# Gated two-branch mixer layer on eight cores: ln_g moved into the input stage, the spatial-mixing bias added by TensorE

**Profiler page.** The page is one execution under the profiler, slowest core; times in us unless marked ns, Lnnn a source line. Parts: engine busy times, 40 slices in busy tenths (PEclk is TensorE's granted clock), DMA queues, the critical chain, the costliest instruction groups (busy, mean ns, idle before and its releaser), DMA issues.

```text
span 665.1 us, 7521 instructions; the slowest of 8 cores (637.4 to 665.1 us)
## 1 busy us (share of the span) xinstructions
PE 517.6 (78%) x2498; PEld 244.4 (37%) x2498; DVE 472.4 (71%) x449; ACT 387.4 (58%) x384; POOL 76.2 (11%) x108
## 2 busy tenths in 40 slices
PE   0213999999877968977878968878978855999993
PEld 0212555543433433433433433433433322444441
DVE  1112799970399799599799599799599784586545
ACT  2213675526796795796796796786797760222211
POOL 3002142221001010011010010010000000000000
PEclk9999999999788888888888889888889986999997
DMA  8999993012312319513322313331200395367332
GB/s 156 175 203 257 209 206 34 0 17 51 37 16 27 62 18 135 77 16 32 57 26 22 56 16 33 56 32 17 47 1 0 96 237 175 87 224 220 135 127 95
DMA packets 55014, 57.98 MB, mean 87 GB/s; under 512 B 40128, under 2 KB 40128, under 8 KB 54976
## 3 DMA queue, kind: packets, MB, share of 16 engines
q0 software_dynamic: 43888, 22.29, 28.3%
q1 hardware_dynamic: 11088, 35.21, 15.8%
HBM read 67.71 MB, written 12.06 MB: 120 GB/s over the span
## 4 chain that ended last, share of the span: by engine, by line
PE 48%; DVE 19%; issue 12%; DMA 11%; ACT 7%; another core or an unknown queue 2%; DVEq 0%; POOL 0%; ACTq 0%; POOLq 0%
PE ps L748 17%; PE ps L792 15%; DVE xc L487 8%; PE ps L727 7%; DMA adaW<-ada_w 6%; PE ps L778 5%; DMA xmT<-w_out 5%; DVE ti L500 4%; ACT tr L369 3%; DVE ps L542 3%; PE ps L805 2%; DVE xcb L494 2%; ACT L348 1%; ACT ti L369 1%
## 5 line engine op out<-in xcount | busy, mean ns | idle before, releaser
L748 PE MATMUL ps<-xmT,wr 128*128 128x512 bf16 x768 | 200.1, 419 | 6.5 <-ACT tr L369 6.5
L748 PEld LDWEIGHTS ps<-xmT,wr 128*128 128x128 bf16 x768 | 80.6, 106 | 118.4 <-issue 46.8
L737 PE MATMUL ps<-xmT,wr 128*128 128x388 bf16 x384 | 77.1, 364 | 22.2 <-DVE V L549 22.2
L778 PE MATMUL ps<-xcb,wg 128*128 128x512 bf16 (+1 forms) x160 | 48.3, 405 | 37.4 <-DVE xcb L494 18.6
L487 DVE SCALAR_TENSOR_TENSOR xc<-ps,par,xc 128x770 f32<-128x770 f32 x72 | 72.0, 1017 | 5.4 <-DVE xc L487 0.5
L537 DVE TENSOR_TENSOR gub<-gub,sp 128x1024 f32<-128x1024 f32 x16 | 19.5, 1222 | 63.6 <-ACT sp L348 63.6
L241 POOL DMA_DIRECT2D wr<-w_in x32 | 31.5, 984 | 278.1 <-PE ps L748 201.2
L792 PE MATMUL ps<-W,V 128*128 128x512 bf16 x256 | 61.1, 386 | 2.5 <-DVE V L549 2.3
L369 ACT ACTIVATE ti<-ps,der 128x1024 f32<-128x1024 f32 (+1 forms) x48 | 41.5, 899 | 33.6 <-PE ps L778 33.0
L737 PEld LDWEIGHTS ps<-xmT,wr 128*128 128x128 bf16 x384 | 40.2, 107 | 56.6 <-issue 36.4
L727 PE MATMUL ps<-W,xmT 128*128 128x512 bf16 x256 | 56.8, 379 | 1.1 <-DVE Bt L594 0.7
(11 more groups left out here) (90 smaller groups left out, 700.2 us busy)
## 6 DMA issues: line engine op xcount, KB each, us to landing
xin<-x SPq DMA_DIRECT2D x16, 512.0 KB, 11.5
wr<-w_in POOLq DMA_DIRECT2D x32, 256.0 KB, 4.5
out<-tr SPq DMA_DIRECT2D x16, 512.0 KB, 2.9
adaW<-ada_w POOLq DMA_DIRECT2D x3, 2048.0 KB, 37.8
gub<-x SPq DMA_DIRECT2D x8, 512.0 KB, 5.1
a<-x SPq DMA_DIRECT2D x8, 512.0 KB, 5.4
yspill<-ystg SPq DMA_DIRECT2D x6, 512.0 KB, 2.6
xmT<-yspill SPq DMA_DIRECT2D x5, 512.0 KB, 9.7
```

What stands on the lines that cost most here:

```text
L737: m = e.matmul(pslice(c + b * 512, 388), lhsT=wr[:, k * 128:(k + 1) * 128], rhs=xmT[:, k * XP + o:k * XP + o + 388], start=(k == 0), stop= ...
L748: m = e.matmul(pslice(c + b * 512, 512), lhsT=wr[:, slot * 1024 + k * 128:slot * 1024 + (k + 1) * 128], rhs=xmT[:, k * XP + o:k * XP + o + ...
L778: m = e.matmul(pslice(c + q0 - c0, q1 - q0), lhsT=wg2[:, wo:wo + 128], rhs=xcb[:, q0:q1], start=True, stop=True)
```

**Old kernel.**

- time, median of 2 runs: 670.61 us (668.85 to 672.38)
- time of the profiled execution: 666.65 us
- span of its slowest core (637.4 to 665.1 us over the cores): 665.1 us
- PE busy: 517.6 us (78%)
- VectorE busy: 472.4 us (71%)
- ScalarE busy: 387.4 us (58%)
- chain that ended last, by engine: PE 48%, VectorE 19%, issue 12%, DMA 11%, ScalarE 7%
- VectorE scale-and-bias pass (L542) in that chain: 3%

**Computes.**

```python
def chunk_sgu(u, v, ln_g, ln_b, w_s, b_s, n_chunks):
    mu = jnp.mean(vf, axis=-1, keepdims=True)
    var = jnp.mean(jnp.square(vf - mu), axis=-1, keepdims=True)
    vn = (vf - mu) * lax.rsqrt(var + LN_EPS) * ln_g + ln_b
    vc = vn.reshape(Bn, n_chunks, CHUNK, SGU_GROUPS, SGU_GROUP_DIM)
    mixed = jnp.einsum('gpq,bnqgc->bnpgc', w_s, vc) + b_s.T[None, None, :, :, None]
    return u * mixed.reshape(...)

def reference(...):
    xc_x = short_conv(xa_x, conv_w, conv_b)                 # 4 taps
    y_l, _, _ = rglru_bidir(xc_x, hf_c, hb_c, *lru_p)       # gates, two scans
    y_s = chunk_sgu(gelu(u_x), gelu(v_x), ln_g, ln_b, w_s, b_s, n_chunks)
    x_new = x + g_x * (concat([y_l * silu(ga), y_s * silu(gb)]) @ w_out)
    return rmsnorm(x_new, final_g)
```

**Change tried.** The normalisation of `v` is split: VectorE subtracts the mean and multiplies by a replicated row of ln_g (`dve_vl`, in place, f32), and ScalarE multiplies by the reciprocal deviation and writes `V` (`act_vh`). The bias of the mixing becomes a product of two five-row bf16 matrices, `lrow` and `rrow`: high and low parts of ln_b, of the row sums of w_s, and of b_s. They are made once in the input stage, and a five-row matmul of 512 columns starts each half of a mixing result, on which the mixing accumulates. `dve_mix` goes.

```diff
...
-                    e.dma_start(out=par[:, P_LNG:P_LNG + 8], in_=lngT_d[:, :]).then_inc(d_ln, 16)
-                    e.dma_start(out=par[:, P_LNB:P_LNB + 8], in_=lnbT_d[:, :]).then_inc(d_ln, 16)
-                    e.dma_start(out=sbrep, in_=sbrep_d[:, :]).then_inc(d_sb, 16)
+                    e.dma_start(out=lnb5, in_=lnbrep_d[0:5, :]).then_inc(d_ln, 16)
+                    e.dma_start(out=lngb[:], in_=lngrep_d[:, :]).then_inc(d_lng, 16)
+                    e.dma_start(out=sb5, in_=sbrep_d[0:5, :]).then_inc(d_sb, 16)
...
         def act_v(e, n):
             e.wait_ge(p_v, n + 1)
             if n >= 4:
-                e.wait_ge(v_vh, n - 3)
+                e.wait_ge(a_vh, n - 3)
             e.activation(out=gv[:, (n % 4) * D:(n % 4 + 1) * D], in_=pslice(fpair("v", n, 0), 1024), func=AF.Gelu_apprx_tanh).then_inc(a_gv)
+
+        def act_vh(e, n):
+            so = (n % 4) * 16
+            e.wait_ge(v_vl, n + 1)
+            e.wait_ge(g_vrs, n + 1)
+            e.activation(out=k3(V[:], T)[:, :, n * 128:(n + 1) * 128], in_=k3(gv[:, (n % 4) * D:(n % 4 + 1) * D], 128), func=AF.Identity,
+                         scale=st3[:, so + 15:so + 16]).then_inc(a_vh)
 
...
             for g in range(9):
                 if g >= 2:
                     act_v(e, 2 * g - 3)
+                    act_vh(e, 2 * g - 4)
                 if g == 5:
                     e.wait_ge(d_conv, 32)
                     act_tap(e, 0, 0)
...
                     act_xm(e, g + 1)
                 if g >= 1:
                     act_v(e, 2 * g - 2)
+                if g >= 2:
+                    act_vh(e, 2 * g - 3)
             act_v(e, 15)
+            act_vh(e, 14)
             act_tap(e, 0, 2)
+            act_vh(e, 15)
             e.wait_ge(p_gx, 1)
             e.wait_ge(v_cst, 4)
-            e.wait_ge(v_vh, 16)
+            e.wait_ge(v_bt, 14)
+            e.wait_ge(a_vh, 16)
             e.wait_ge(p_tr, 18)
             for h in range(8):
...
-        def dve_mix(e, h, i):
-            f = pslice(fpair("mix", h, i), 1024).rearrange("p (n c) -> p n c", c=128)
-            e.wait_ge(p_mix, 2 * h + i + 1)
-            e.scalar_tensor_tensor(out=f, in0=f, scalar=par[:, P_LNG + h:P_LNG + h + 1],
-                                   in1=Bt[:, h * 128:(h + 1) * 128].unsqueeze(1).to_broadcast([128, 8, 128]), op0=ALU.mult, op1=ALU.add).then_inc(v_mx)
-
         def dve_fin(e, h, i):
             f = pslice(fpair("mix", h, i), 1024)
-            e.wait_ge(v_mx, 2 * h + i + 1)
+            e.wait_ge(p_mix, 2 * h + i + 1)
...
-        def dve_vhat(e, n):
+        def dve_vl(e, n):
             so = (n % 4) * 16
             g = gv[:, (n % 4) * D:(n % 4 + 1) * D]
-            e.wait_ge(g_vrs, n + 1)
-            e.tensor_scalar(out=k3(V[:], T)[:, :, n * 128:(n + 1) * 128], in0=k3(g, 128), scalar1=st3[:, so + 12:so + 13],
-                            scalar2=st3[:, so + 15:so + 16], op0=ALU.subtract, op1=ALU.mult).then_inc(v_vh)
+            if n == 0:
+                e.wait_ge(d_lng, 16)
+            e.wait_ge(v_mv, n + 1)
+            e.scalar_tensor_tensor(out=g, in0=g, scalar=st3[:, so + 12:so + 13], in1=lngb[:], op0=ALU.subtract, op1=ALU.mult).then_inc(v_vl)
 
...
-        def dve_bt(e):
+
+        def dve_rows_left(e):
+            z = der[0:5, Q_ROW:Q_ROW + 6]
+            e.wait_ge(g_ident, 1)
+            e.tensor_tensor(out=z[:, 0:1], in0=ident[0:5, 3:4], in1=ident[0:5, 4:5], op=ALU.add).then_inc(v_bt)
+            e.tensor_tensor(out=z[:, 2:3], in0=ident[0:5, 1:2], in1=ident[0:5, 4:5], op=ALU.add).then_inc(v_bt)
+            e.wait_ge(v_bt, 2)
+            e.tensor_scalar(out=z[:, 1:2], in0=z[:, 0:1], scalar1=-1.0, scalar2=1.0, op0=ALU.mult, op1=ALU.add).then_inc(v_bt)
+            e.tensor_scalar(out=z[:, 3:4], in0=z[:, 2:3], scalar1=-2.0, scalar2=1.0, op0=ALU.mult, op1=ALU.add).then_inc(v_bt)
+            e.tensor_scalar(out=z[:, 4:5], in0=ident[0:5, 2:3], scalar1=-2.0, scalar2=1.0, op0=ALU.mult, op1=ALU.add).then_inc(v_bt)
+            e.wait_ge(v_bt, 5)
+            e.wait_ge(d_ln, 16)
+            e.tensor_scalar(out=lnb5, in0=lnb5, scalar1=z[:, 1:2], scalar2=z[:, 0:1], op0=ALU.mult, op1=ALU.add).then_inc(v_bt)
+            e.wait_ge(v_bt, 6)
+            e.tensor_copy(out=hi5, in_=lnb5).then_inc(v_bt)
+            e.wait_ge(v_bt, 7)
+            e.tensor_scalar(out=lnb5, in0=lnb5, scalar1=ident[0:5, 2:3], scalar2=None, op0=ALU.mult).then_inc(v_bt)
+            e.wait_ge(v_bt, 8)
+            e.scalar_tensor_tensor(out=lrow[0:5, :], in0=hi5, scalar=z[:, 4:5], in1=lnb5, op0=ALU.mult, op1=ALU.add).then_inc(v_bt)
+
+        def dve_rows_right(e):
+            z = der[0:5, Q_ROW:Q_ROW + 6]
+            fb = fpair("bt", 0, 0)
+            e.wait_ge(d_sb, 16)
+            e.wait_ge(v_bt, 9)
             e.wait_ge(p_bt, 1)
-            e.wait_ge(d_sb, 16)
-            e.wait_ge(d_ln, 32)
-            fb = fpair("bt", 0, 0)
-            for g in range(8):
-                e.scalar_tensor_tensor(
-                    out=Bt[:, g * 128:(g + 1) * 128], in0=pslice(fb + g * 128, 128),
-                    scalar=par[:, P_LNB + g:P_LNB + g + 1], in1=sbrep[:, g * 128:(g + 1) * 128], op0=ALU.mult, op1=ALU.add).then_inc(v_bt)
+            e.tensor_scalar(out=lnb5, in0=ps[0:5, fb:fb + 1024], scalar1=z[:, 1:2], scalar2=None, op0=ALU.mult).then_inc(v_bt)
+            e.wait_ge(v_bt, 10)
+            e.scalar_tensor_tensor(out=sb5, in0=sb5, scalar=z[:, 0:1], in1=lnb5, op0=ALU.mult, op1=ALU.add).then_inc(v_bt)
+            e.wait_ge(v_bt, 11)
+            e.tensor_copy(out=hi5, in_=sb5).then_inc(v_bt)
+            e.wait_ge(v_bt, 12)
+            e.tensor_scalar(out=sb5, in0=sb5, scalar1=z[:, 2:3], scalar2=None, op0=ALU.mult).then_inc(v_bt)
+            e.wait_ge(v_bt, 13)
+            e.scalar_tensor_tensor(out=rrow[0:5, :], in0=hi5, scalar=z[:, 3:4], in1=sb5, op0=ALU.mult, op1=ALU.add).then_inc(v_bt)
 
...
             for g in range(9):
                 if g >= 2:
                     dve_bn(e, 2 * g - 3)
-                    dve_vhat(e, 2 * g - 4)
+                    dve_vl(e, 2 * g - 3)
+                if g == 2:
+                    dve_rows_left(e)
                 if g == 4:
-                    dve_bt(e)
+                    dve_rows_right(e)
                 if g == 5:
                     e.wait_ge(d_conv, 32)
                     dve_conv(e, 0, 0)
...
                 if g <= 6:
                     dve_xs(e, 2 * g + 4)
                     dve_xs(e, 2 * g + 5)
-                if g >= 2:
-                    dve_vhat(e, 2 * g - 3)
                 if g >= 1:
                     dve_bn(e, 2 * g - 2)
+                    dve_vl(e, 2 * g - 2)
             dve_bn(e, 15)
-            dve_vhat(e, 14)
+            dve_vl(e, 15)
             dve_conv(e, 0, 2)
+            e.wait_ge(v_bt, 14)
             dve_cast(e, 0)
-            dve_vhat(e, 15)
             e.wait_ge(p_gx, 1)
             e.wait_ge(d_bg, 16)
             e.wait_ge(p_v, 16)
             e.tensor_tensor(out=gxt, in0=pslice(fpair("gx", 0, 0), 1024), in1=bgrep[:], op=ALU.add).then_inc(v_gx)
-            e.wait_ge(v_bt, 8)
+            e.wait_ge(v_bt, 14)
...
-                dve_mix(e, h, 0)
                 dve_fin(e, h, 0)
-                dve_mix(e, h, 1)
                 dve_fin(e, h, 1)
...
         def pe_mix(e, h, i):
             c = pe_free(e, "mix", h, i)
-            for n in range(8):
-                o = h * T + (8 * i + n) * 128
-                m = e.matmul(pslice(c + n * 128, 128), lhsT=V[:, o:o + 128], rhs=wsTb[:, h * 128:(h + 1) * 128],
-                             start=True, stop=True, skip_group_check=True)
+            if h == 0 and i == 0:
+                e.wait_ge(v_bt, 14)
+            for b in range(2):
+                e.matmul(pslice(c + b * 512, 512), lhsT=lrow[0:5, h * 128:(h + 1) * 128],
+                         rhs=rrow[0:5, h * 128:(h + 1) * 128].unsqueeze(1).to_broadcast([5, 4, 128]),
+                         start=True, stop=False, skip_group_check=True)
+                for n in range(4 * b, 4 * b + 4):
+                    o = h * T + (8 * i + n) * 128
+                    m = e.matmul(pslice(c + n * 128, 128), lhsT=V[:, o:o + 128], rhs=wsTb[:, h * 128:(h + 1) * 128],
+                                 start=False, stop=True, skip_group_check=True)
             m.then_inc(p_mix)
 
...
                     for hf in range(2):
-                        i = e.matmul(pslice(c + hf * 512, 512), lhsT=ones_b, rhs=wsTb[:, hf * 512:(hf + 1) * 512], start=True, stop=True)
+                        i = e.matmul(ps[0:5, c + hf * 512:c + (hf + 1) * 512], lhsT=ones_b[:, 0:5], rhs=wsTb[:, hf * 512:(hf + 1) * 512], start=True, stop=True)
...
```

More of the change, by code:

```diff
@@ L16 @@
 NCORES = 8
-P_CT, P_ADAB, P_NG, P_CW, P_CB, P_BA, P_BX, P_LAM, P_LNG, P_LNB = 0, 16, 40, 48, 80, 88, 104, 120, 136, 144
-NPAR = 152
-Q_CS, Q_MODX, Q_MODC, Q_GMX, Q_GMC, Q_E1, Q_SP, Q_CL, Q_CH, Q_HBA, Q_HBX, Q_NEGH = 0, 16, 32, 48, 56, 64, 80, 96, 112, 128, 144, 160
```

(33 more changed lines are left out.)

**Outcome.** Run time went up by 0.61%.

| | before | after |
|---|---|---|
| time, median | 670.98 us (17 runs) | 674.0 us (18 runs) |
| ratio, 95% interval | | 1.0061 (1.0038 to 1.0083) |
| time of the profiled execution | 666.65 us | 674.29 us |
| spans of the cores | 637.4 to 665.1 us | 665.2 to 672.7 us |

What follows compares the result with a forecast made beforehand. VectorE was taken to set the end of each head, and VectorE and PE to be near full in the input stage. 670.6 - 19.6 (heads) + 11 (input stage) = about 662 us, 8 times in 10 between 650 and 673.

Steps and rivals of the forecast that it cites:

- The input stage, forecast at 11 us: Input stage: about 6 us for the split normalisation plus 8 us for making the rows, some 3 us fitting idle time.
- the 3 us of idle time: Input stage: of the 14 us of added work, some 3 us would fit into idle time, leaving 11 us.
- the pass is on the path: Heads: VectorE sets the end; taking out both scale-and-bias passes and a 0.17 us wait saves 2.9 us a head.
- nearly all of it arrives: Heads 0 to 6: ScalarE's third tap ends in time, so 7 x 2.8 = 19.6 us is gained.
- The five-row matmuls: Heads: four 512-column matmuls add 0.9 us a head on PE, about 1.7 at the lower clock, within 3.17 us idle.
- Head 7 was wrongly left out of the sum: Head 7: its saving lies beside the load of the output weights, so only heads 0 to 6 were counted.
- The strongest way to the other side: Input stage grows 20 us by VectorE-ScalarE waits; heads give 1.2 us each as ScalarE's taps bind: 682 us; slower: 0.06.

**Why the prediction was wrong.**

The main cause of the outcome is the input stage: it grew from 86.4 to 101.6 us, which is more than the heads gave. With that part of the change taken out again, and only the removed scale-and-bias pass and the five-row matmuls kept, the kernel took 658.6 us, ratio 0.9826 (0.9773 to 0.9878) to the kernel before, against 674.0 us for the whole change: the input stage costs 15.4 us, the heads give 12. The forecast of 662 us had 11 us lost in the input stage and 19.6 us gained in the heads. Measured were 15.2 us lost there and, on the slowest core from the first gate matmul to the end, 10.7 us gained; so two steps failed, and the one on the heads by more.

- **The input stage, forecast at 11 us, cost 15.** The prediction counted 14 us more for VectorE and let 3 of them fit into idle time. The 14 was right: 16 times 1.285 instead of 0.833 us is 7.2, the passes that make `lrow` and `rrow` took 4.5 and 5.6 us, and the 2.15 us for `Bt` went away, 15.2 us in all with the short gaps between those passes; VectorE's busy time in the stage grew by 14.5 us (72.77 to 87.23, mean of the cores). What failed is the 3 us of idle time. VectorE stood idle 13.6 us of the stage before and 14.3 after: none of it took up the extra passes. With the passes that make the rows left out the kernel took 667.2 us (6.8 less), with the normalisation of `v` as before 669.5 us (4.5 less). Both parts count; neither alone explains it. That ScalarE's 16 new passes of 1.15 us add to the loss is not shown: with them gone, and the normalisation as before, VectorE's idle time was 15.8 us, not less.
- **That the pass is on the path was right, and so was its size.** From the end of a head's second `dve_gg` (the product of gelu(u) and silu(gb), VectorE's last work before the removed passes) to the next gate matmul the time fell from 16.80 to 14.03 us, 2.8 us, the number of the forecast.
- **That nearly all of it arrives was wrong.** ScalarE makes the first tap of the next head's convolution in three pieces. The prediction compared the third of them with VectorE's convolution, found it in time, and stopped there. Behind that tap ScalarE runs two square roots (4.14 us), a table load and the silu of the next head's `ga`, and the first half of `u` takes over the PSUM pair that the silu reads. In the head looked at, that silu ends 16.31 us after the second `dve_gg`, before and after. Before, VectorE's cast, on which the gate matmuls wait, ended at 16.25 us: VectorE and ScalarE were level (16.43 us both in the mean of heads 1 to 7), and 1.7 us of gate matmuls lay between the silu and `u`. After, `u` waits for the silu. So it could come earlier by 18.30 - 16.56 = 1.74 us, not by 2.8.
- **Of the 1.74 us, the clock took 1.28 back on the mean head.** In the head looked at PE idles before the gates and again before `u`, about 4.4 us (2.95 and 1.47). In the 6.2 us from the gates on, the granted clock was 0.62 in the mean, between the two levels (1.2 and 2.4 GHz), after 1.00 in the 6.8 us before; the eight matmuls of the first half of `u` took 3.57 us, where they took 1.89 us in head 0 at a granted clock of 1.00. The Trainium skill, page "TensorE: Matmul & The Clock Gate", section "What's actually happening", says that the throttled state is the default and activity releases it; the trace agrees, with 1.00 up to the gates and 0.62 from there on. The way from `u` to the next second `dve_gg` grew from 29.92 to 31.20 us as its granted clock fell from 0.91 to 0.87; at the same clock it took the same time before and after (28.9 to 29.3 us at 0.94). What is left is 0.46 us a head in the mean.
- **On the slowest core more was left, and that the prediction did not foresee.** Before, the cores took between 46.8 and 49.3 us a head, each by its own sequence of granted clocks; after, all took 47.7 to 47.8. The slowest gained 1.5 us a head, the two fastest lost 1.0. Why the clock falls into one sequence or another was not tested.
- **The test that ScalarE's silu now ends the head.** With ScalarE's second square root cut by 1.7 us, the changed kernel fell from 674.0 to 649.7 us; the kernel before, with the same cut, took 669.8 us, ratio 0.9991 (0.9953 to 1.0029). ScalarE's chain ends the head only since VectorE's was shortened.
- **The five-row matmuls** cost nothing that shows, as forecast: with them the heads took 328.3 and 330.2 us, with the pass simply left out 329.2 us. The reason was another: PE's wait of 3.17 us for the first half that `dve_fin` stores, which the prediction counted as room, went away with the passes (22.2 us in seven heads before, 0.1 us after), and PE now waits for the silu instead (8.8 us in seven heads).
- **Head 7 was wrongly left out of the sum.** From its cast to the first output matmul the cores took 26.0 us before and 30.3 us after (means): it has the new wait and the low clock, and no convolution behind it to gain from. With ScalarE's square root cut in the heads before it, it took 26.0 us again. The remaining 3.5 us of the end lie in the output stage, where PE waits for the second half of the output weights (14.7 us on the slowest core before, 18.1 after). Their load took 23.2 to 32.6 us over the cores before and 30.6 to 33.6 after. Counted from its own first instruction, each core starts that load within 5 us of the others after the change, within 21 us before; that they load together may be the reason, and was not tested.

The strongest way to the other side in the prediction, 20 us lost in the input stage and only 1.2 us gained a head, pointed at both places. Its mechanisms were others: not waits between VectorE and ScalarE, but VectorE's own work filled the input stage, and not ScalarE's taps, but its silu bound the heads.

**What to carry to other kernels.**

When a pass is taken from one engine, follow every other engine's chain past the place where both meet, to its last reader: two chains that end within 0.1 us of each other give back little if only one is shortened. Do not take idle time of an engine in a stage for room: here 14.5 us more of VectorE's work, some of it on five partitions only, lengthened the stage by 15.2 us, and the 13.6 us in which VectorE stood idle stayed. Look at what a new wait does to TensorE's clock in the next stretch. And where the slowest core sets the time, look at all cores: here the slowest gained from the shorter heads, the mean core hardly, and the fastest lost.

**What the runs showed of the hardware that was not expected.**

- A VectorE pass over 5 partitions costs what it costs over 128: scalar-tensor-tensor of 1024 elements took 1.273 us at 5x1024 and 1.285 us at 128x1024. A tensor-scalar pass over 5x1024, with one tensor operand, took 0.740 us with it in SBUF and 1.265 us with it in PSUM. The Trainium skill, page "VectorE: DVE Perf Modes", section "Mode 2×_2P — use both read ports for one tensor", says that one f32 tensor in SBUF can use both read ports, and that a second tensor or PSUM excludes it; these numbers agree.
- Shortening ScalarE by 1.7 us a head gave 3.6 us from one head to the next (47.76 to 44.17 us, mean of heads 1 to 7): 1.55 us by the earlier `u`, and 2.04 us because the stretch behind it ran at a higher granted clock (31.20 us at 0.87, 29.16 us at 0.94).
